# A two-model, four-layer transformer step on one core: five barriered blocks with layer loops become one block with the layers written out

## The chip, the core and the metric

The kernel runs on one core of a Trainium2 chip. A core has five engines with instruction streams of their own: PE (TensorE, matrix products into the eight PSUM banks), DVE (VectorE), ACT (ScalarE), Pool (GpSimd) and SP (which here issues the weight DMAs). They meet only through semaphores: an instruction adds to a semaphore when it is done, and another engine waits until the count has reached a number. DMA engines move data between HBM and SBUF. The time is the device time of one execution in microseconds; the median of three runs is given, and the profile is of one more execution.

## The reference

256 tokens of width 1024 pass two layers of a first kind, two layers of a second kind and a last norm. All is float32.

```python
def first_block(x, ...):
    for l in range(DEPTH):                                            # DEPTH = 2
        x = x + 0.5 * swiglu(rms_norm(x, ffn1_norm[l]), ffn1_w1[l], ffn1_w3[l], ffn1_w2[l])   # d_ff = 2816
        h = rms_norm(x, mix_norm[l])
        z = h @ w_in[l]                                               # 1024 x 6752: q, k, v, gates, latents
        y_na, y_gla, y_mla = neighborhood attention, gated linear attention, latent attention of z
        gt = jax.nn.sigmoid(gates)
        x = x + (gt[0] * (y_na @ w_br_na[l]) + gt[1] * (y_gla @ w_br_gla[l]) + gt[2] * (y_mla @ w_br_mla[l])) @ w_out[l]
        x = x + 0.5 * swiglu(rms_norm(x, ffn2_norm[l]), ffn2_w1[l], ffn2_w3[l], ffn2_w2[l])

def second_block(x, ...):
    for l in range(DEPTH):
        z = rms_norm_2(x, norm_g[l]) @ w_in[l]
        o_a, o_b, o_c = forgetting attention, convolution of 31 taps, sparse attention of z, each times silu(gate)
        x = x + concatenate([o_a, o_b, o_c]) @ w_out[l]
    return rms_norm_2(x, final_g)
```

## The kernel before

**Matrix products.** Each float32 product is three passes of TensorE: high part times high part, high times low, low times high. So every weight is split: ACT copies a unit of raw weights (128 x 2048) to `whi` (line 295, "hi" in the tables), DVE subtracts it from the raw ones to give `wlo` (line 306, "lo"). Activations are split in the same way into `hT_hi` (ACT, line 240) and `hT_lo` (DVE, line 246).

**The ring.** Weight units pass through a ring of three slots (`RING = 3`, class `Ring`, line 251). SP may load unit u when unit u-3 has been split (`lo_ready`), ACT may convert unit u when PE has used unit u-3 (`unit_used >= u - 2`), DVE follows ACT, PE follows DVE. A unit beyond the length of the ring's list isn't converted.

**The norm between parts.** ACT squares x by tiles of 128 tokens (line 203), Pool takes the rsqrt (lines 212, 213), DVE scales (line 219), PE transposes 16 blocks (line 230), ACT and DVE write hT. Then the next part's matmuls start. There are three norms in a layer of the first kind and one in a layer of the second.

**The order of the work.** The feed-forward part (class `FFN`) converts its units in a fixed pattern, with a loop of four rounds on each engine (`FF_LOOP`); its last calls are `r.act_high(act, u0 + FFN_UNITS + 1)` and the same on DVE, which convert the first two units of what follows, where the ring has such units. The mixing part and the second kind of layer run from tables of words, one per engine (`PE1`, `ACT1`, `DVE1`, `PE2`, `ACT2`, `DVE2`), in which each engine does its steps strictly in the order written. In the second kind of layer the output projection is four units, in the order w_out.0, w_out.2, w_out.1, w_out.3 (line 2072); these are units 19, 21, 22 and 23 of 24, unit 20 being `pw`. w_out.3 waits for the third output block: DVE `out.2` (line 2406), ACT `out.2` (line 2210), DVE `out_low.2` (line 2411). DVE's `x_add` (line 2518) adds the projection to x.

**Blocks, loops, barriers.** The program has five blocks, each of which ends with a barrier of all engines: the loads of x and constants; a first-kind layer in a hardware loop over l; a second-kind layer in such a loop; and the last norm. Each layer has its own ring, its own semaphores counted from zero, and ends like this (lines 1608, 2565):

```python
        nc.all_engine_barrier(sems_to_clear=s.numbers())
```

The loops read the layer's weights at addresses that depend on the register l. After each barrier ACT issues the DMA of the norm's gain, SP the first three weight units, and ACT and DVE convert units 0 and 1 around the norm:

```python
                for t in range(NT):
                    norm.act_squares(act, 0, t)
                act.wait_ge(s.params0_in, 16)
                ring.act_high(act, 0)
                for kk in K_ORDER:
                    norm.act_high(act, 0, kk, gain[0])
                ring.act_high(act, 1)
```

## Time and profile before

| | |
|---|---|
| median of 3 runs | 1776.27 us (1771.61 to 1777.88) |
| the profiled execution | 1780.08 us |
| its span, first to last instruction | 1777.7 us |
| mean granted TensorE clock | 0.97 of full |
| busy: PE, PE weight loads, DVE, ACT, Pool | 1694.1, 1515.3, 1026.8, 802.8, 243.0 us |
| instructions | 27325 |
| read from HBM | 271.61 MB |

PE is the matmul, PEld the weight load that runs beside it. Granted clock is the share of full speed (2.4 GHz; half is 1.2 GHz) that the chip allowed TensorE. In the rows by time, the number in square brackets is the idle time of that engine just ahead of the row and what ended it; "issue" means nothing that the profile shows. SPq and ACTq are DMA issues.

### The profile page before, as it was taken

Reading aid. Unit: us, or ns where it says so; the run is one execution under the profiler, and the core shown is the slowest. Engines: PE = TensorE matmul, PEld = TensorE weight load, DVE = VectorE, ACT = ScalarE, POOL = GpSimd, SP = SyncE. Lnnn points to the kernel's source line nnn. Section 1 sums busy time; section 2 is a strip of 40 time slices with the busy share of each in tenths; the row PEclk is TensorE's granted clock in tenths of the full one; section 3 lists DMA queues with packets and bytes.
Section 4 is the critical chain, followed back from the end, with each engine's and each line's share of the span. In section 5 each row is a group of like instructions: output and inputs, shape, how many; then the busy total and the mean of one; then the engine's idle time right before and its main releaser. Section 6 shows DMA issues by size and latency. Waiting matters only on the chain. (4 is left out here: it accounts for less than half of the span.)

```text
span 1777.7 us, 27325 instructions
## 1 busy us (share of the span) xinstructions
PE 1694.1 (95%) x11146; PEld 1515.3 (85%) x11146; DVE 1026.8 (58%) x1162; ACT 802.8 (45%) x1054; POOL 243.0 (14%) x222
## 2 busy tenths in 40 slices
PE   7999999999999996999999999999998899979997
PEld 7999888889989996999978888989997888768785
DVE  4444557665754443444465764764443588736974
ACT  4443456543443343444455653454333545534553
POOL 0000230001000000000041010100000088003930
PEclk9999999999999998999999999999999899988988
DMA  7657454433545553656745342555552652154511
GB/s 228 212 177 221 164 171 140 137 101 119 188 149 185 188 165 104 209 188 194 218 143 181 102 131 72 190 166 180 191 177 81 207 177 79 70 149 155 166 39 75
DMA packets 207751, 275.07 MB, mean 155 GB/s; under 512 B 19014, under 2 KB 168232, under 8 KB 207144
## 3 DMA queue, kind: packets, MB, share of 16 engines
q1 hardware_dynamic: 205800, 272.66, 48.2%
q8 instruction: 70, 1.15, 0.3%
q10 hardware_dynamic: 1856, 1.06, 0.3%
q14 instruction: 25, 0.20, 0.0%
HBM read 271.61 MB, written 1.08 MB: 153 GB/s over the span
## 5 line engine op out<-in xcount | busy, mean ns | idle before, releaser
L306 DVE TENSOR_TENSOR wlo<-raw,whi 128x2048 fp32r<-128x2048 f32 (+1 forms) x258 | 583.9, 2266 | 447.4 <-ACT whi L295 446.5
L295 ACT ACTIVATE whi<-raw 128x2048 fp32r<-128x2048 f32 (+1 forms) x258 | 484.6, 1880 | 430.6 <-PE bank L371 118.7
L371 PE MATMUL bank<-hT_hi,whi 128*128 128x256 f32 x1408 | 401.5, 285 | 6.2 <-DVE hT_lo L246 6.2
L371 PE MATMUL bank<-hT_lo,whi 128*128 128x256 f32 x1408 | 400.8, 285 | 0.0
L371 PE MATMUL bank<-hT_hi,wlo 128*128 128x256 f32 x1408 | 400.7, 285 | 0.0
L371 PEld LDWEIGHTS bank<-hT_hi,whi 128*128 128x128 f32 x1408 | 272.9, 194 | 9.0 <-DVE wlo L306 7.0
L371 PEld LDWEIGHTS bank<-hT_lo,whi 128*128 128x128 f32 x1408 | 272.9, 194 | 1.4
L371 PEld LDWEIGHTS bank<-hT_hi,wlo 128*128 128x128 f32 x1408 | 272.7, 194 | 0.0
L384 PE MATMUL bank<-whi,Y 128*128 128x512 f32 x704 | 223.8, 390 | 0.0
L384 PEld LDWEIGHTS bank<-whi,Y 128*128 128x128 f32 x704 | 132.3, 188 | 26.8
L384 PE MATMUL bank<-wlo,Y 128*128 128x512 f32 x352 | 137.4, 390 | 0.0
L212 POOL TENSOR_SCALAR st<-st 128x1 f32<-128x1 f32 x16 | 5.0, 310 | 962.8 <-ACT X L203 962.8
L760 PE MATMUL bank<-hT_hi,whi 128*128 128x256 f32 x448 | 129.3, 289 | 0.4 <-ACT G L1085 0.4
L760 PE MATMUL bank<-hT_hi,wlo 128*128 128x256 f32 x448 | 126.7, 283 | 0.0
L760 PE MATMUL bank<-hT_lo,whi 128*128 128x256 f32 x448 | 126.7, 283 | 0.0
L1823 PE MATMUL bank<-hT_hi,whi 128*128 128x256 f32 x288 | 87.6, 304 | 10.0 <-DVE hT_lo L246 5.4
L420 ACT ACTIVATE X<-bank 128x512 f32<-128x512 f32 x44 | 26.3, 598 | 156.3 <-PE bank L371 156.3
L760 PEld LDWEIGHTS bank<-hT_hi,whi 128*128 128x128 f32 x448 | 85.7, 191 | 5.5 <-issue 3.8
L760 PEld LDWEIGHTS bank<-hT_lo,whi 128*128 128x128 f32 x448 | 85.8, 192 | 0.1
L1823 PE MATMUL bank<-hT_lo,whi 128*128 128x256 f32 x288 | 85.8, 298 | 0.0
L1823 PE MATMUL bank<-hT_hi,wlo 128*128 128x256 f32 x288 | 85.8, 298 | 0.0
L760 PEld LDWEIGHTS bank<-hT_hi,wlo 128*128 128x128 f32 x448 | 85.8, 191 | 0.0
(382 smaller groups left out, 2866.0 us busy)
## 6 DMA issues: line engine op xcount, KB each, us to landing
raw<-in_ffn_w SPq DMA_DIRECT2D x132, 1024.0 KB, 5.6
raw<-in_w_in SPq DMA_DIRECT2D x80, 1024.0 KB, 5.5
raw<-in_w_out SPq DMA_DIRECT2D x16, 1024.0 KB, 4.9
raw<-in_w_br_na SPq DMA_DIRECT2D x4, 1024.0 KB, 5.2
raw<-in_w_br_mla SPq DMA_DIRECT2D x4, 1024.0 KB, 5.8
raw<-in_w_br_gla SPq DMA_DIRECT2D x4, 1024.0 KB, 5.9
raw<-in_cmp_k_w SPq DMA_DIRECT2D x4, 1024.0 KB, 7.5
raw<-in_cmp_v_w SPq DMA_DIRECT2D x4, 1024.0 KB, 5.5
```

What stands on the lines that cost most here:

```text
L212: chain(pool.tensor_scalar(m["st"][:, 2 + t:3 + t], m["st"][:, t:t + 1], 1.0 / D, EPS, ALU.mult, ALU.add))
L295: act.activation(m["whi"][:, slot, 0:w], m["raw"][:, slot, 0:w], ACT.Copy).then_inc(s.hi_ready, 1)
L306: dve.tensor_tensor(m["wlo"][:, slot, 0:w], m["raw"][:, slot, 0:w], m["whi"][:, slot, 0:w].bitcast(F32), ALU.subtract).then_inc(s.lo_ready, 1)
L371: mm = pe.matmul(B[bank][:, mt * T:(mt + 1) * T], a, b, start=(n == 0 and k == 0), stop=(n == KK - 1 and k == 2))
L384: mm = pe.matmul(B[4 + 2 * t + half][:, :], a, b, start=(start and mt == 0 and k == 0), stop=(last and mt == 1 and k == 2))
L420: act.activation(self.sil(par), B[par][:, :], ACT.Silu).then_inc(s.silu_ready, 1)
L760: mm = pe.matmul(B[bank][:, mt * T:(mt + 1) * T], a, b, start=(kk == 0 and k == 0), stop=(kk == KK - 1 and k == 2))
L1823: mm = pe.matmul(B[bank][:, mt * T:(mt + 1) * T], a, b, start=(n == 0 and k == 0), stop=(n == KK - 1 and k == 2))
```

## The change

The whole program becomes one block. The two layer functions no longer open blocks; they return their five instruction streams (class `Part`), which are called one after the other for layer 0 and 1 of the first kind, 0 and 1 of the second kind and the last norm. l is a number of the compile time, so each layer's code stands on its own. No barrier is left between layers and no semaphore is cleared: class `Past` gives for every semaphore how far the layers before have raised it, and each wait adds that. One ring and one list of 258 units (105 in each layer of the first kind, 24 in each of the second) runs through; the units of a later layer follow those of the one before in the slots, and their first two are converted at the end of the layer before. The gain of the next norm is loaded on SP some way ahead. In the second kind of layer the words `hi.24 hi.25` and `lo.24 lo.25` are new in the tables: units 24 and 25 are the next layer's first two; in the last layer they don't exist. `x_add` now signals after each tile. The identity and mask copies are made once, at the start. The last norm uses the common norm code, its squares start after each tile's x, and its gain goes to KEEP, loaded when that is free.

```diff
@@ program
-        with nc.Fori(0, DEPTH) as l:
-            first_layer(nc, A, mem, l)
-        with nc.Fori(0, DEPTH) as l:
-            second_layer(nc, A, mem, l)
-        final_norm(nc, A, mem, out)
+        s = Signals(nc, ctx, SIGNALS)
+        mem = dict(locals())
+        ring = Ring(mem, s, 2 * RING_WIDTH1 + 2 * WIDTH2, 2 * RING_DMAS1 + 2 * DMAS2)
+        norm = Norm(mem, s)
+        parts = [first_layer(nc, A, mem, s, ring, norm, l) for l in range(DEPTH)]
+        parts += [second_layer(nc, A, mem, s, ring, norm, l) for l in range(DEPTH)]
+        parts.append(final_norm(nc, A, mem, s, norm, out))
...
+            @block.scalar
+            def _(act):
...
+                act.wait_ge(s.x_in, 16)
+                for t in range(NT):
+                    norm.act_squares(act, 0, t)
+                act.wait_ge(s.consts_in, 16)
+                act.activation(ident_r[:, :], C("ident"), ACT.Copy)
+                act.activation(mask_r[:, :], C("causal"), ACT.Copy).then_inc(s.mask_ready, 1)
+                for part in parts:
+                    part.scalar(act, chain)
...
+            @block.gpsimd
+            def _(pool):
+                chain = Chain(pool, s.pool_chain)
+                pool.wait_ge(s.cleared, 1)
+                pool.wait_ge(s.consts_in, 16)
+                for part in parts:
+                    part.gpsimd(pool, chain)
+class Past:
+    def __init__(self, first, second):
+        self.first, self.second = first, second
+    def __getattr__(self, name):
+        return self.first * RAISED1.get(name, 0) + self.second * RAISED2.get(name, 0)
@@ first_layer
+    part, past = Part(), Past(l, 0)
+    n0, U0 = 3 * l, l * len(RING_WIDTH1)
+    UM, UF2 = U0 + FFN_UNITS, U0 + FFN_UNITS + NMIX
+    ffn = [FFN(m, s, ring, 2 * l, U0, n0), FFN(m, s, ring, 2 * l + 1, UF2, n0 + 2)]
...
-                ffn[1].sp(sp, l, A["ffn2_w1"], A["ffn2_w3"], A["ffn2_w2"])
+        ffn[1].sp(sp, l, A["ffn2_w1"], A["ffn2_w3"], A["ffn2_w2"], next_norm)
...
-                act.dma_start(gain[0], layer("ffn1_norm").rearrange("a (p k) -> p (a k)", p=P)).then_inc(s.params0_in, 16)
-                act.wait_ge(m["x_in"], 16)
-                for t in range(NT):
-                    norm.act_squares(act, 0, t)
-                act.wait_ge(s.params0_in, 16)
-                ring.act_high(act, 0)
+        if l:
+            for t in range(NT):
+                norm.act_squares(act, n0, t)
+        act.wait_ge(s.params0_in, 16 * (l + 1))
+        if l == 0:
+            ring.act_high(act, 0)
...
-        nc.all_engine_barrier(sems_to_clear=s.numbers())
+    return part
@@ tables of the second kind of layer
-    turn.12 hi.21 out.1 ln_high hi.22 turn.13 turn.14 hi.23 conv_out out.2
+    turn.12 hi.21 out.1 ln_high hi.22 turn.13 turn.14 hi.23 conv_out hi.24 hi.25 out.2
...
-    lo.21 conv_out lo.22 out_low.1 conv_low out.2 lo.23 out_low.2 x_add.0 x_add.1
+    lo.21 conv_out lo.22 out_low.1 conv_low out.2 lo.23 out_low.2 lo.24 lo.25 x_add.0 x_add.1
@@ second_layer
+    part, past = Part(), Past(DEPTH, l)
+    n0, U0 = 3 * DEPTH + l, DEPTH * len(RING_WIDTH1) + l * len(WIDTH2)
...
+            if step == "pw" and l + 1 < DEPTH:
+                src = A["norm_g_2"][bass.ds(l + 1, 1)]
+                sp.dma_start(gain, src.rearrange("a (p k) -> p (a k)", p=P)).then_inc(s.params0_in, 16)
...
-                ring.act_high(act, 0)
...
-                ring.act_high(act, 1)
-                act.activation(ident_r[:, :], C("ident"), ACT.Copy)
-                act.activation(mask_r[:, :], C("causal"), ACT.Copy).then_inc(s.mask_ready, 1)
...
-                    if t:
-                        ins.then_inc(s.x_ready, 1)
+            ins.then_inc(s.x_ready, 1)
@@ final_norm
+        sp.wait_ge(s.shifted, past.shifted)
+        sp.wait_ge(s.hidT_done, past.hidT_done)
+        sp.dma_start(g, A["final_g_2"].rearrange("(a n) -> a n", a=1).to_broadcast([P, D])).then_inc(s.gain_in, 16)
```

In most other lines of the diff a wait for a number n becomes a wait for `past.<semaphore> + n`.

ACT at the end of the first layer's second feed-forward part, before. Line 420 is the silu, 426 the copy of the hidden block, 203 the squares; the jump at 169 is the layer loop. The squares are the first rows of the block (here of the next one in the code):

```order
248 L295 ACTIVATE whi<-raw 128x2048 [waits unit_used,landed1]
249 L420 ACTIVATE X<-bank 128x512 [waits gated,unit_used]
250 L295 ACTIVATE whi<-raw 128x2048 [waits unit_used,landed2]
251 L426 ACTIVATE Y<-X 128x2x256 [waits unit_used,gated]
252 L651 UNCONDITIONAL_BRANCH
253 L169 REGISTER_ALU [waits barrier_Pool_Activation_PE_DVE_SP_release]
254 L169 COMPARE_AND_BRANCH
255 L171 UNCONDITIONAL_BRANCH
256 L2087 UNCONDITIONAL_BRANCH
257 L2090 ISA
258 L2090 DMA par<-in_norm_g 128x8
259 L203 ACT_TABLE_LOAD
```

The same place in the changed kernel (391 is the conversion, 516 the silu, 522 the copy, 299 the squares, 336 hT_hi):

```order
248 L391 ACTIVATE whi<-raw 128x2048 [waits unit_used,landed1]
249 L516 ACTIVATE X<-bank 128x512 [waits gated,unit_used]
250 L391 ACTIVATE whi<-raw 128x2048 [waits unit_used,landed2]
251 L391 ACTIVATE whi<-raw 128x2048 [waits unit_used,landed0]
252 L522 ACTIVATE Y<-X 128x2x256 [waits unit_used,gated]
253 L391 ACTIVATE whi<-raw 128x2048 [waits unit_used,landed1]
254 L299 ACTIVATE X,st<-x 128x1024 [waits x_ready]
255 L299 ACTIVATE X,st<-x 128x1024 [waits x_ready,sumsq_ready]
256 L336 ACTIVATE hT_hi<-bank,par 128x256 [waits xT_done,params0_in,sumsq_ready]
257 L336 ACTIVATE hT_hi<-bank,par 128x256 [waits xT_done] x3
```

Two conversions have moved ahead of the squares, and barrier, jumps, DMA and table load between them are gone.

ACT at the end of a second-kind layer, before (2205 copies transposed probabilities, 2250 is conv_out, 2210 is out.2):

```order
383 L2205 ACTIVATE X<-bank 128x512 [waits pT_done]
384 L295 ACTIVATE whi<-raw 128x2048 [waits unit_used,landed2]
385 L2250 ACTIVATE Y<-G 128x2x256 [waits o_squared]
386 L2210 ACTIVATE Y<-X 128x2x256 [waits yf_ready]
387 L1735 UNCONDITIONAL_BRANCH
388 L171 REGISTER_ALU [waits barrier_Pool_Activation_PE_DVE_SP_release]
```

And in the changed kernel, the first of the two such layers (2282, 2327 and 2287 are the same three; 391 is the conversion):

```order
623 L2282 ACTIVATE X<-bank 128x512 [waits pT_done]
624 L391 ACTIVATE whi<-raw 128x2048 [waits unit_used,landed2]
625 L2327 ACTIVATE Y<-G 128x2x256 [waits pw_gated]
626 L391 ACTIVATE whi<-raw 128x2048 [waits unit_used,landed0]
627 L391 ACTIVATE whi<-raw 128x2048 [waits unit_used,landed1]
628 L2287 ACTIVATE Y<-X 128x2x256 [waits yf_ready]
629 L299 ACTIVATE X,st<-x 128x1024 [waits x_ready]
```

Between conv_out and out.2 there are now two conversions, units 24 and 25, each with its wait for a slot that PE has used.

## Rows read from the trace of the kernel before

**Rows 1.** The page, busy time of each engine.
```profile
PE 1694.1 (95%) x11146; PEld 1515.3 (85%) x11146; DVE 1026.8 (58%) x1162; ACT 802.8 (45%) x1054; POOL 243.0 (14%) x222
```

**Rows 2.** Windows: stretch, length; busy PE, PEld, DVE, ACT, POOL; clock, DMA.
```profile
497.00:684.00 187.00, 187.00 (x1318) 176.57 (x1319) 89.20 (x62) 73.54 (x59) 0.00 (x0) 1.00 0.49 157
```

**Rows 3.** Timeline, first boundary: start, duration, what, [idle before, ended by].
```profile
691.17 1.28 ACT L203 ACT_TABLE_LOAD   x1 [16.06 <-issue]
...
695.56 3.65 PE L230 MATMUL bank<-consts,X 128*128 128x128 f32 x16 [10.94 <-DVE X L219]
...
702.83 0.55 PE L371 MATMUL bank<-hT_hi,whi 128*128 128x256 f32 x1 [3.61 <-DVE hT_lo L246]
```

**Rows 4.** Timeline, PE at the second and the third boundary.
```profile
1378.64 1.97 PE L230 MATMUL bank<-consts,X 128*128 128x128 f32 x8 [7.47 <-DVE X L219]
...
1384.67 0.36 PE L1823 MATMUL bank<-hT_hi,whi 128*128 128x256 f32 x1 [1.77 <-DVE hT_lo L246]
...
1574.85 1.97 PE L230 MATMUL bank<-consts,X 128*128 128x128 f32 x8 [7.58 <-DVE X L219]
...
1582.76 0.55 PE L1823 MATMUL bank<-hT_hi,whi 128*128 128x256 f32 x1 [3.60 <-DVE hT_lo L246]
```

**Rows 5.** Timeline, PE at a norm inside a block.
```profile
207.70 3.44 PE L230 MATMUL bank<-consts,X 128*128 128x128 f32 x16 [3.03 <-DVE X L219]
211.12 0.76 PE L749 MATMUL bank<-whi,hT_hi 128*128 128x512 f32 x1
```

**Rows 6.** Timeline, second DVE scaling: inside a block, and with Pool beside it.
```profile
208.35 0.75 DVE L219 TENSOR_SCALAR X<-x,st 128x1024 f32<-128x1024 f32 x1 [0.71 <-POOL st L213]
...
1379.21 1.16 POOL L2537 MEMSET G<- 36x1280 f32 x1
1379.30 1.62 DVE L219 TENSOR_SCALAR X<-x,st 128x1024 f32<-128x1024 f32 x1 [0.71 <-POOL st L213]
```

**Rows 7.** Windows of 7 us, PE alone: busy (matmuls), clock, DMA.
```profile
496.82:503.82 7.00, 7.00 (x53) 0.87 0.01 2
...
702.83:709.83 7.00, 7.00 (x44) 0.71 0.50 151
1384.67:1391.67 7.00, 7.00 (x45) 0.76 0.35 53
1582.76:1589.76 7.00, 7.00 (x41) 0.66 0.22 21
1415.32:1422.32 7.00, 7.00 (x46) 0.76 0.78 243
...
530.00:537.00 7.00, 7.00 (x61) 1.00 0.44 156
```

**Rows 8.** Timeline, ACT and DVE at the end of the third layer.
```profile
1551.76 0.63 ACT L2210 ACTIVATE Y<-X 128x512 fp32r<-128x512 f32 x1 [1.90 <-DVE X L2406]
...
1551.65 2.28 DVE L306 TENSOR_TENSOR wlo<-raw,whi 128x2048 fp32r<-128x2048 f32 x1
1553.85 0.69 DVE L2411 TENSOR_TENSOR Y<-X,Y 128x512 fp32r<-128x512 f32 x1
1564.60 1.28 DVE L2518 TENSOR_TENSOR x<-x,bank 128x512 f32<-128x512 f32 x2 [10.06 <-PE bank L2072]
```

**Rows 9.** Timeline, a wait inside the third layer: ACT, then PE.
```profile
1411.03 1.91 ACT L295 ACTIVATE whi<-raw 128x2048 fp32r<-128x2048 f32 x1 [6.08 <-issue]
...
1415.32 0.39 PE L1823 MATMUL bank<-hT_hi,whi 128*128 128x256 f32 x1 [2.46 <-DVE wlo L306]
```

**Rows 10.** Timeline, the end: DVE; and ACT's second square at a norm inside.
```profile
1765.69 1.28 DVE L2518 TENSOR_TENSOR x<-x,bank 128x512 f32<-128x512 f32 x2 [1.44 <-PE bank L2072]
...
1771.99 2.48 DVE L2603 SCALAR_TENSOR_TENSOR X<-x,st,G 128x1024 f32<-128x1024 f32 x2 [5.01 <-DMA G<-in_final_g]
...
206.09 1.06 ACT L203 ACTIVATE X<-x 128x1024 f32<-128x1024 f32 x1
```

**Rows 11.** Timeline, the start: ACT's first conversion.
```profile
10.46 1.91 ACT L295 ACTIVATE whi<-raw 128x2048 fp32r<-128x2048 f32 x1 [2.27 <-DMA raw<-in_ffn_w]
```

More of the change, by code:

```diff
@@ L163, in _ @@
             @block.vector
             def _(dve):
[L165 to L173 removed]
+                chain = Chain(dve, s.dve_chain)
+                dve.memset(st[:, 255:256], -0.5)
+                dve.memset(par[:, 8:768], 0.0).then_inc(s.cleared, 1)
@@ new lines, in _, with sync, tensor, scalar @@
+                dve.wait_ge(s.x_in, 16)
+                dve.wait_ge(s.consts_in, 16)
+                for part in parts:
+                    part.vector(dve, chain)
+            @block.gpsimd
[3 more added lines that the diff above has]
+                pool.wait_ge(s.consts_in, 16)
+                for part in parts:
+                    part.gpsimd(pool, chain)
+class Part:
+    def sync(self, f):
+        self.sync = f
+    def tensor(self, f):
+        self.tensor = f
+    def scalar(self, f):
+        self.scalar = f
+    def vector(self, f):
+        self.vector = f
+    def gpsimd(self, f):
+        self.gpsimd = f
@@ L184, in __getattr__ @@
         return self.named[name]
-    def numbers(self):
-        n = sorted(s.num for s in self.all)
-        assert n == list(range(n[0], n[0] + len(n)))
-        return range(n[0], n[-1] + 1)
+class Past:
[3 more added lines that the diff above has]
+        return self.first * RAISED1.get(name, 0) + self.second * RAISED2.get(name, 0)
 class Norm:
@@ new lines, in final_norm, with _ @@
+def final_norm(nc, A, m, s, norm, out):
+    x, st, X, KEEP = m["x"], m["st"], m["X"], m["KEEP"]
+    part, past, n0 = Part(), Past(DEPTH, DEPTH), 3 * DEPTH + DEPTH
+    g = KEEP[:, 0:D]
+    @part.sync
+    def _(sp):
+        sp.wait_ge(s.shifted, past.shifted)
+        sp.wait_ge(s.hidT_done, past.hidT_done)
+        sp.dma_start(g, A["final_g_2"].rearrange("(a n) -> a n", a=1).to_broadcast([P, D])).then_inc(s.gain_in, 16)
+        for t in range(NT):
+            sp.wait_ge(s.out_ready, t + 1)
+            sp.dma_start(out[0, t * P:(t + 1) * P, :], X[:, t * D:(t + 1) * D]).then_inc(s.out_stored, 16)
+        sp.wait_ge(s.out_stored, 16 * NT)
+    @part.tensor
+    def _(pe):
+        pass
+    @part.scalar
+    def _(act, chain):
+        for t in range(NT):
+            norm.act_squares(act, n0, t)
+    @part.gpsimd
+    def _(pool, chain):
+        for t in range(NT):
+            norm.pool_rsqrt(pool, chain, n0, t)
+    @part.vector
+    def _(dve, chain):
+        dve.wait_ge(s.gain_in, 16)
+        for t in range(NT):
+            dve.wait_ge(s.rs_ready, 2 * n0 + t + 1)
+            dve.scalar_tensor_tensor(X[:, t * D:(t + 1) * D], x[:, t, :], st[:, 4 + t:5 + t], g, ALU.mult, ALU.mult)\
+                .then_inc(s.out_ready, 1)
+    return part
```

3391 lines of the change are left out of this document (1685 added, 1706 removed).

## The prediction

> **What bounds the kernel now.** I read the busy shares first. TensorE has work for 1694.1 of 1777.7 us [rows 1], so only its idle time, and the stretches in which its clock is halved, can be won back by moving work around. Next I asked for the busy time of long stretches. Inside a feed-forward part TensorE is busy 187.00 of 187.00 us, with DVE at 89.20 and ACT at 73.54 [rows 2], so there nothing waits. Then I listed TensorE's instructions by time around the places where one part of the program ends and the next begins, and looked for the idle time printed at their ends. That leaves three kinds of gap: at the ends of the barriered blocks [rows 3, 4], at the norms that stand inside a block [rows 5], and two waits inside each second-type layer, of which one is 2.46 us [rows 9].
>
> A block end costs, from the last matmul of one layer to the first weight matmul of the next (a gap row's start less its idle time is the end of the work before):
> - first to first layer: 695.56 - 10.94 = 684.62 to 702.83, 18.21 us [rows 3]
> - first to second type: 1378.64 - 7.47 = 1371.17 to 1384.67, 13.50 us [rows 4]
> - second to second: 1574.85 - 7.58 = 1567.27 to 1582.76, 15.49 us [rows 4]
>
> A norm inside a block does the same arithmetic (add to x, squares, rsqrt, scale, 16 transposes, hT) and there the weights of the next part have been loaded and split beforehand: 207.70 - 3.03 = 204.67 to 211.12, 6.45 us [rows 5]. The kernel has four such norms, and they look alike. This is the template for what a boundary costs once barrier, loop branch, table load, weight load and split are off the path.
>
> **The change part by part.**
>
> *Barriers and layer loops go, and the ring runs on.* What the boundary then holds is the template. At the first boundary that is 18.21 - 6.45 = 11.76 us less. Before a second-type layer one thing differs: Pool clears G right after its two rsqrt steps (1.16 us), and the second DVE scaling beside it takes 1.62 us instead of 0.75 [rows 6]. Pool's order stays, so I add 0.87 us to the template, 7.32 us. Second boundary: 13.50 - 7.32 = 6.18. Third: 15.49 - 7.32 = 8.17. Together 26.1 us. The first boundary had 10.94 us of idle where the second had 7.47, and ACT sat on "issue" until 691.17 [rows 3]: 3.47 us that no semaphore explains, at a far jump back. The Trainium skill (Runtime: NRT & Kernel Launch, Instruction fetch mechanics) says that a taken branch out of the fetched window stalls until the target has been fetched, and that straight code is streamed. The trace agrees at the first boundary (10.94 against 7.47) and not at the third, which jumps back too and has 7.58. By either reading the jumps between layers are gone.
>
> The conversions that move ahead of the boundary (the "hi" copy on ACT, 1.91 us [rows 11], and the "lo" subtraction on DVE, for two units at each of three boundaries) land in the last units of the layer before. At the end of a feed-forward part the cover is the down projection, where both engines idle, and the template has them already: cost nothing. If the cover were gone, it would be 2 x 1.91 us a boundary.
>
> *The clock after a gap.* The records show full clock over most of the span and half clock after idle TensorE. I count matmuls of the 128x256 form in 7 us: 61 undisturbed; 53 after a norm inside a block; 44, 45 and 41 after the three boundaries [rows 7]. If each boundary becomes a norm, 9 + 8 + 12 = 29 matmul slots of 7/61 = 0.115 us come back, 3.3 us. Bounds: nothing (0), and all of the dips (17 + 16 + 20 slots, 6.1 us); I take 3.3, since the template's row is the nearest.
>
> *The tail of the first of the two second-type layers.* Here the new order costs. On ACT two conversions (units 24 and 25 of the ring, the next layer's first) are put ahead of the last output copy "out.2". Unit 25 may overwrite its slot only when unit 22 has been used, which is w_out.1, the last but one block of the layer's output projection. The last block, w_out.3, needs out.2 and then DVE's "out_low.2". So TensorE ends w_out.1 and waits for: one conversion 1.91 us, the copy 0.63, the subtraction 0.69 [rows 8, 11]. With the usual 0.1 us overlap of neighbours and two hand-overs that is 3.2 us. Before, the subtraction was over at 1553.85 + 0.69 = 1554.54, and TensorE was half through w_out.3 only at 1564.60 [rows 8], so there was no wait. After the gap of 2.46 us at 1415.32 only 46 of 61 matmuls ran in 7 us [rows 7, 9]; a gap of 3.2 us should drop the clock too, 15 x 0.115 = 1.7 us. Together 4.9 us; bounds 0 (no wait) and 3.2 + 2.3 (as after the third boundary, 20 slots) = 5.5. I take 4.9. In the last layer the two conversions don't exist and the price is not paid. The two lo steps behind out_low.2 on DVE take 2 x 2.28 us and then the first addition to x 1.28 us [rows 8], 5.8 in all. w_out.3 lasts twice the time from its half at 1564.60 to the end at 1567.27, 5.3 us, and some 1.7 more at half clock, so both fit under it. The Trainium skill (TensorE: Matmul & The Clock Gate, Architectural detail) calls ACT and DVE strictly first in, first out. The trace agrees: at 1411.03 a conversion stood 6.08 us behind DMA issues of its own queue while its consumer idled [rows 9]. If ACT could let out.2 pass, the sum would be 4.9 us better.
>
> *The end.* Before, the last DVE add to x ends at 1765.69 + 1.28 = 1766.97, and the first output scaling starts at 1771.99, since the gain was loaded only then (its wait is on that DMA) [rows 10]. Now the gain is loaded long before, and tile 0 is normed under the second half of w_out.3. What is left is tile 1's chain: square start to DVE scale start is 208.35 - 206.09 = 2.26 us at a norm [rows 6, 10]; with 0.1 us ahead of it the scale starts at 1769.3 and ends 1.24 later (2.48 for two), at 1770.6, instead of 1774.5. That is 3.9 us; the store behind it is the same.
>
> *The start.* Weights are issued a little earlier, but x, constants and three weight units share the same DMA engines, and the first conversion waited for its weights until 10.46 [rows 11]. The identity and mask copies move onto ACT into this same wait. Bounds from -0.7 us (the issue could move up to just behind the constants) to +0.7 (the two copies if they are not covered). I take 0. The parameters' DMAs, past offsets in the semaphore counts and compile-time addresses are on no path that TensorE waits for.
>
> **Sum.** -26.1 (boundaries) - 3.3 (clock) + 4.9 (tail wait) - 3.9 (end) = -28.4 us. The profiled execution took 1780.08 us, so it becomes 1751.7. The median of the three runs shown is 1776.27, 3.8 us below the profiled one; the same saving gives 1748 us.
>
> **The rivals.**
> - *No tail wait.* Something makes it vanish, for instance out.2 was ready in another order. For: nothing on ACT but order causes it. Against: rows 9, and the count on slot reuse. 1748 - 4.9 = 1743 us.
> - *The first unit comes late.* The barrier's idle time turns into a wait for "wlo" of the next part's first units at all three boundaries. For: at 1415.32 such a wait took 2.46 us. Against: the template, where the same ring shows none. 1748 + 3 x 2.46 = 1755 us.
> - *Slower: the jumps that stay.* Each of the four feed-forward parts keeps a loop with three jumps back, twelve in all. Today none costs TensorE anything (187.00 of 187.00, rows 2). The code around them is laid out anew and twice as long; if each jump back cost what the first boundary's did, 3.47 us, that is 12 x 3.47 = 41.6 us and 1748 + 41.6 = 1790 us. From the ninth such jump (28.4 / 3.47 = 8.2) the kernel is slower than before. Against: the loops' bodies are unchanged and it would take all of them.
> - *It doesn't do what it says.* The counted waits hold the engines as long as the barriers did, for instance a count that asks for more than the layer needs. Then it stays near 1776 us. Against: squares on ACT wait for x alone in the new order.
>
> **Chances.** Forecast 0.72 (own range 1744 to 1753), no tail wait 0.12, late unit 0.10, slower 0.03, no effect 0.03. The range that reaches into the second and third case is 1740 to 1757. A change of 0.3%, 5 us, is about what can be told from none here. Every case but the last two is well past that, so faster 0.94, same 0.03, slower 0.03.
>
> **What the new profile would show.** Idle TensorE ahead of the transposes of about 3.0 us at all boundaries, no table load on the squares, and first weight matmuls about 6.5 us (first boundary) and 7.3 us (the others) behind the last one. A new idle of some 3.2 us on TensorE in the output projection of the third layer, ended by DVE's Y, with an ACT conversion ended just ahead, and none in the fourth layer. About 53 matmuls in the 7 us behind a boundary. The output scaling some 2.3 us behind the last add. I am wrong if the boundaries keep more than 8 us, if the 187 us of a feed-forward part grow, or if w_out.3 starts without a wait.

## The result, and the profile after

The changed kernel takes 1750.39 us (median of 4 runs, 1749.09 to 1750.93) where the kernel before takes 1773.94 (4 runs beside it, 1771.25 to 1777.88): ratio 0.986, 95% interval 0.9843 to 0.9877. In two more comparisons it was at 1746.27 against 1774.49 and at 1749.72 against 1775.82. The prediction, 1748 in 1740 to 1757, holds. The profiled execution fell from 1780.08 to 1750.93 us, 29.2 us; part of that is how the clock fell in one execution, as the experiments show.

The page, of the changed kernel: span, busy time of each engine, and the clock in 40 slices. It answers to [rows 1].

```profile
span 1749.1 us, 26797 instructions
PE 1690.3 (97%) x11146; PEld 1511.1 (86%) x11146; DVE 1025.7 (59%) x1162; ACT 798.1 (46%) x1049; POOL 242.3 (14%) x222
PEclk9999999999999999999999999999999889988998
```

The same 11146 matmuls fill 97% of a shorter span. On ACT 5 of 1054 instructions are gone, 3 of them table loads. Of the 28.6 us that the span lost, TensorE's busy time gives 3.8 (1694.1 to 1690.3, less time at half clock); the rest, 24.8 us, was idle time.

The first boundary (answers to [rows 3]), timeline of ACT and then of PE, with idle time and its end in brackets:

```profile
683.78 1.06 ACT L299 ACTIVATE X<-x 128x1024 f32<-128x1024 f32 x1 [3.56 <-DVE x L603]
...
688.14 1.16 PE L326 MATMUL bank<-consts,X 128*128 128x128 f32 x8 [0.31 <-DVE X L315]
689.88 0.35 PE L467 MATMUL bank<-hT_hi,whi 128*128 128x256 f32 x1 [0.59 <-DVE hT_lo L342]
```

ACT squares the first tile at once when DVE has added it, where it sat on "issue" until 691.17 before. The last matmul ended at 683.64, so the first weight matmul comes 6.24 us behind it (18.20 before). No unit of weights is waited for: the last wait is for hT.

The second and the third boundary (answer to [rows 4]), PE and the DVE scaling that it waits for:

```profile
1359.76 1.16 PE L326 MATMUL bank<-consts,X 128*128 128x128 f32 x8 [3.02 <-DVE X L315]
1362.09 1.97 PE L326 MATMUL bank<-consts,X 128*128 128x128 f32 x8 [1.18 <-DVE X L315]
1364.04 0.55 PE L1906 MATMUL bank<-hT_hi,whi 128*128 128x256 f32 x1
...
1360.42 1.62 DVE L315 TENSOR_SCALAR X<-x,st 128x1024 f32<-128x1024 f32 x1 [0.71 <-POOL st L309]
...
1554.22 1.16 PE L326 MATMUL bank<-consts,X 128*128 128x128 f32 x8 [2.04 <-DVE X L315]
...
1559.31 0.55 PE L1906 MATMUL bank<-hT_hi,whi 128*128 128x256 f32 x1
```

1359.76 - 3.02 = 1356.74 to 1364.04 is 7.30 us (13.50 before), 1552.18 to 1559.31 is 7.13 (15.48 before). The slow second scaling, 1.62 us, is still there.

The tail of the third layer (answers to [rows 8]), ACT, DVE, PE:

```profile
1541.57 1.91 ACT L391 ACTIVATE whi<-raw 128x2048 fp32r<-128x2048 f32 x1 [3.52 <-PE bank L2155]
1543.38 0.61 ACT L2287 ACTIVATE Y<-X 128x512 fp32r<-128x512 f32 x1
...
1544.03 0.69 DVE L2485 TENSOR_TENSOR Y<-X,Y 128x512 fp32r<-128x512 f32 x1 [10.45 <-ACT Y L2287]
...
1544.87 0.47 PE L2155 MATMUL bank<-whi,Y 128*128 128x512 f32 x1 [3.40 <-DVE Y L2485]
```

This is the predicted new wait, 3.40 us. The conversion starts when PE has used a unit, out.2 (L2287) stands behind it, VectorE behind that, and TensorE waits. From 1544.87 to the layer's end at 1552.18 the last block takes 7.31 us.

The end (answers to [rows 10]), DVE:

```profile
1741.05 1.29 DVE L2592 TENSOR_TENSOR x<-x,bank 128x512 f32<-128x512 f32 x2 [1.43 <-PE bank L2155]
1742.26 1.28 DVE L2673 SCALAR_TENSOR_TENSOR X<-x,st,KEEP 128x1024 f32<-128x1024 f32 x1
1744.80 1.29 DVE L2673 SCALAR_TENSOR_TENSOR X<-x,st,KEEP 128x1024 f32<-128x1024 f32 x1 [1.26 <-POOL st L309]
```

The first output tile follows the last addition without a pause; 8.12 us pass from the last matmul to the end (12.02 before).

Windows of PE (answer to [rows 2, 7]): a feed-forward part, then 7 us behind a norm inside a block and behind the three boundaries; busy (matmuls), clock, DMA.

```profile
497.00:683.00 186.00, 186.00 (x1314) 1.00 0.56 181
...
495.80:502.80 7.00, 7.00 (x52) 0.86 0.01 2
689.88:696.88 7.00, 7.00 (x57) 1.00 0.13 15
1364.04:1371.04 7.00, 7.00 (x44) 0.71 0.00 0
1559.31:1566.31 7.00, 7.00 (x47) 0.76 0.00 0
```

Behind the first boundary the clock is full in this profile, but not in each: the same window of e0_after has 0.86. Behind the other two TensorE still runs part of the window at 1.2 GHz (means of 0.71 and 0.76 of 2.4 GHz). The prediction wanted about 53 matmuls in each of the three; they are 57, 44 and 47.

### The profile page after: what moved, and what is told of

Its sections match the earlier page's. It is cut to its first block, busy times and chain, and to the rows that moved or that the text cites. A ratio compares the mean times of both kernels' runs of the same rounds, so it can differ in the third digit from the quotient of the medians.

```text
span 1749.1 us, 26797 instructions
## 1 busy us (share of the span) xinstructions
PE 1690.3 (97%) x11146; PEld 1511.1 (86%) x11146; DVE 1025.7 (59%) x1162; ACT 798.1 (46%) x1049; POOL 242.3 (14%) x222
## 4 chain that ended last, share of the span: by engine, by line
PE 87%; DVE 7%; ACT 3%; ACTq 1%; issue 1%; DMA 0%; POOL 0%; SPq 0%; POOLq 0%; DVEq 0%
PE bank L467 29%; PE bank L480 13%; PE bank L854 9%; PE bank L843 7%; PE bank L1906 5%; PE bank L1039 4%; PE bank L2155 3%; DVE wlo L402 3%; ACT whi L391 2%; PE bank L1123 2%; PE bank L1884 1%; PE bank L2000 1%; PE bank L957 1%; PE bank L982 1%; PE bank L326 1%; PE bank L2058 1%
```

## The experiments

In all of them a boundary is measured from the end of the last matmul of one layer to the start of the first weight matmul of the next, in the profile, and a stretch is what lies between two such gaps. All edits are to the changed kernel unless it says otherwise.

**e0_after and e10_after: the changed kernel again.**

> The changed kernel itself, timed beside its variants. By every theory 1748 to 1753 us, 20 to 27 us below the kernel before. If the excess of the one profiled execution of before (1780.08 against a median of 1774) is chance, the ratio stays at 0.984 to 0.988.

> The changed kernel again, beside the two others. The gaps between last and first matmul at the three boundaries are 6.2 to 6.3, 7.3 and 7.1 us as in its two profiles, the end 8.12 us, and 0.984 to 0.988 of the kernel before. The stretches of work between norms differ from profile to profile by up to 1.2 us each with where the half clock falls.

1746.27 us (1742.91 to 1749.88, 5 runs), 0.9835 of the kernel before (0.9812 to 0.9858); later 1749.72 (1744.82 to 1751.54), 0.9845 (0.9826 to 0.9864). The boundaries of the three profiles agree to 0.03 us: 6.24, 6.27, 6.24; 7.30 each time; 7.13 each time. What differs is the clock. Each execution comes with its mean granted clock, and the five of e0_after lie roughly on a line: 0.977 with 1749.88, 0.979 with 1749.44, 0.980 with 1746.27, 0.981 with 1745.25, 0.983 with 1742.91. A thousandth of clock is worth 1.2 us, and the same program gets between 0.977 and 0.983. A difference of under 3 us between two medians of five runs is within that; it is read from the boundaries and stretches instead.

**e1_order: out.2 ahead of the next layer's units.**

```diff
-    turn.12 hi.21 out.1 ln_high hi.22 turn.13 turn.14 hi.23 conv_out hi.24 hi.25 out.2
+    turn.12 hi.21 out.1 ln_high hi.22 turn.13 turn.14 hi.23 conv_out out.2 hi.24 hi.25
```

> The changed kernel, with ScalarE's out.2 of the second-type layers ahead of the next layer's first two units (hi.24 hi.25) rather than behind them. Theory (ScalarE's two conversions of 1.92 us each hold back the high half that w_out.3 waits for): only the first second-type layer changes, the 3.2 to 3.4 us wait of PE L2155 and the clock dip of 1.7 us after it go, so 4.9 to 5.2 us less than the changed kernel, some 1745.5 us; w_out.3 of the third layer takes 5.5 us again, and the first matmul of the fourth layer stays 7.1 us behind its end. Rival (the two conversions are only moved onto the layer's start, where the next layer's first unit then comes late): the wait at w_out.3 goes but the first matmul of the fourth layer comes up to 3.8 us later, and the time falls by under 1.5 us. Second rival (what w_out.3 waits for is VectorE's lo.23 ahead of out_low.2, not ScalarE): no change.

ACT in the third layer's tail:

```profile
1533.10 0.63 ACT L2287 ACTIVATE Y<-X 128x512 fp32r<-128x512 f32 x1 [1.91 <-DVE X L2480]
1537.80 1.92 ACT L391 ACTIVATE whi<-raw 128x2048 fp32r<-128x2048 f32 x1 [4.07 <-PE bank L2155]
1543.24 1.92 ACT L391 ACTIVATE whi<-raw 128x2048 fp32r<-128x2048 f32 x1 [3.52 <-PE bank L2155]
```

out.2 runs 4.7 us ahead of the first of the two conversions, TensorE has no idle time at w_out.3, and the third layer takes 183.55 us (188.13, 186.96 and 187.79 in the three profiles of the changed kernel): 4.1 us less. The third boundary is 7.31 us, against 7.13 in the changed kernel, so the conversions were not moved onto it; both rivals fall. Not all of the 4.1 us is the order's: 3.40 are the wait; the rest of a layer's length differs from profile to profile, mostly with the clock. e5_unrolled below has the same wait and a third layer of only 182.83 us, for its clock stayed full behind the wait:

```profile
1544.87:1552.18 7.31, 7.31 (x24) 0.77 0.41 76
...
1542.58:1548.27 5.69, 5.69 (x24) 1.00 0.25 21
```

These are windows of PE over the last block of the projection, w_out.3, in the changed kernel and in e5_unrolled. The median, 1744.89 us (1739.19 to 1747.14), is only 1.4 below that of e0_after, less than the 4.9 expected and less than the clock's spread; in its profile a stretch that has nothing to do with the edit (the mixing part of the second layer, 280.27 against 279.3 us) gave 1 us back. That the wait is gone is shown; that the time falls by 4 to 5 us is not.

**e3_no_carry: the first two units of a layer are converted in that layer.** Of the diff, ACT's side; VectorE's mirrors it, and the two calls at the end of the second feed-forward part and hi.24, hi.25 go:

```diff
         act.wait_ge(s.params0_in, 16 * (l + 1))
-        if l == 0:
-            ring.act_high(act, 0)
+        ring.act_high(act, U0)
         for kk in K_ORDER:
             norm.act_high(act, n0, kk, gain[0])
-        if l == 0:
-            ring.act_high(act, 1)
+        ring.act_high(act, U0 + 1)
```

> The changed kernel, but the ring stops at each layer's end: the first two units of every next layer are converted (ScalarE, then VectorE) at the next layer's start, the first behind the squares and scalings, the second behind the normalised input, as in the kernel before; the blocks and barriers are still gone and the loads still run on. Theory A (the gain is the barriers', the conversions lie in ScalarE's and VectorE's idle time at a layer's start): the three boundaries keep their 6.24, 7.30 and 7.13 us to within 0.5 us each, the wait at w_out.3 goes (4.9 us), so 3.4 to 5 us less than the changed kernel, about 1746.5 us. Theory B (carrying the two units over is itself part of the gain): each of three boundaries grows by 1.92 us of ScalarE and up to 2.3 us of VectorE, 2 to 4 us each, together with the 4.9 us back some 1 to 7 us more than the changed kernel.

DVE and PE at the first boundary:

```profile
689.66 2.29 DVE L402 TENSOR_TENSOR wlo<-raw,whi 128x2048 fp32r<-128x2048 f32 x1 [0.28 <-ACT whi L391]
691.87 1.26 DVE L342 SCALAR_TENSOR_TENSOR hT_lo<-bank,par,hT_hi 128x256 fp32r<-128x256 f32 x3
...
692.50 0.36 PE L468 MATMUL bank<-hT_hi,whi 128*128 128x256 f32 x1 [1.91 <-DVE hT_lo L342]
```

The boundaries are 7.38, 7.86 and 7.86 us, 2.4 us more in sum: VectorE's subtraction of 2.29 us stands ahead of the first hT half, and TensorE's idle time there grew from 0.59 to 1.91. Theory A said at most 0.5 each, B at least 2; the truth is 0.6 to 1.1, mostly under the norm. The wait at w_out.3 is gone here too (third layer 182.74 us). Both together should give 2.5 us less; the median is 1746.88 us (1744.11 to 1751.79), 0.6 above e0_after. Carrying the two units over was worth 2.4 us at the boundaries and cost 3.4 us of waiting at the tail, 5 where the clock falls behind the wait.

**e4_busy: matmuls that compute nothing in the norms** (the three constants are 24, 6 and 5).

```diff
+            if n:
+                self.keep_busy(pe, n, (DUMMY0, DUMMY1)[t])
             pe.wait_ge(s.xn_ready, 2 * n + t + 1)
 ...
+        if n:
+            self.keep_busy(pe, n, DUMMY2)
```

> The changed kernel, with 35 matmuls of the 128x128 identity by the 128x256 mask into a bank that nobody reads, in each of the 7 norms behind the first (24 ahead of the first half's transposes, 6 ahead of the second's, 5 behind); they compute nothing that is used. Theory (the half clock after each norm comes of TensorE's idle time in it): the 7 us windows behind the norms, which hold 44 to 58 of the 60 or 61 matmuls of an undisturbed window, all hold 58 or more; some 60 slots of 0.115 us come back, 5 to 7 us in all, about 1745 us. Each norm may pay up to 0.2 us where a filler stands ahead of a transpose. Rival (the half clock is not set by what TensorE does in the gap): the windows stay as they are, and the time rises by 0 to 1.5 us for the fillers.

Windows of 7 us behind an inner norm and the three boundaries:

```profile
495.52:502.52 7.00, 7.00 (x58) 1.00 0.00 0
689.05:696.05 7.00, 7.00 (x57) 1.00 0.13 15
1362.47:1369.47 7.00, 7.00 (x58) 1.00 0.01 2
1551.97:1558.97 7.00, 7.00 (x58) 1.00 0.00 0
```

The clock is full in these four windows, so what TensorE does in the gap sets it. 1740.67 us (1740.01 to 1745.31) is 5.6 below e0_after, as expected (the 1745 us expected is missed, since e0_after itself came out lower). But the count of matmuls, by which the prediction measured the clock, stands at 57 or 58 and not at 61, though no half clock is left. Two of the missing 3 or 4 come of the counting: a window in the middle of a part also counts two matmuls that began before it, one that starts with the first matmul does not. The other one or two are the short waits for the hT halves. And the gain is not where I put it: the six stretches up to the second boundary changed by 0.7 us or less each. Windows of e0_after show why; the first two are gaps, last to first matmul, at an inner norm, the others stretches between gaps, the third layer first:

```profile
203.56:210.23 6.67, 3.64 (x16) 0.74 0.46 158
...
877.25:883.49 6.24, 2.33 (x18) 1.00 0.51 168
...
1363.90:1550.85 186.95, 179.39 (x1100) 0.93 0.40 127
210.23:489.24 279.01, 278.07 (x1770) 1.00 0.44 141
```

The half clock falls largely into the gap itself, where TensorE has little to do, and sometimes it does not come at all. In the stretch behind it the clock is 1.00. The second-type layers are the ones with 0.93: they have idle time of their own (in e0_after 2.1 us at a weight unit and 1.5 us at the transposes in the third, 1.5 and 1.8 us in the fourth). With the fillers the third has

```profile
1362.47:1545.05 182.58, 175.20 (x1102) 0.95 0.41 129
```

and goes from 186.96 to 182.58 us, the fourth from 181.89 to 178.77. That is where the gain is. How fillers in the norm ahead leave more full clock later in such a layer no run shows; e5_unrolled has a third layer as short, 182.83 us, with no filler, so part of it can be how the clock fell in one profile.

**e6_all: e1_order and e4_busy together, and GpSimd's memset later.**

```diff
             norm.pool_rsqrt(pool, chain, n0, t)
+        pool.wait_ge(s.xn_ready, 2 * n0 + 2)
         chain(pool.memset(G[0:36, 4672:5952], 0.0))
```

> The changed kernel with three edits: out.2 ahead of the two conversions (as in e1_order), the filling matmuls in the norms (as in e4_busy), and GpSimd's memset in the second-type layers behind a wait for the second scaling of the norm, so that it no longer runs beside it. The first two: from e4_busy's 1740.7 us, 3.4 us of wait and about 1.7 us of half clock at w_out.3 go. The memset: VectorE's second scaling takes 0.75 us in place of 1.62 in both second-type layers, and the gap from last to first matmul there 6.3 us in place of 7.09 and 6.93, 1.5 us in all. Sum: 1734 us, range 1732 to 1738. Rival (the scaling's 1.62 us is not the memset's): 1735.5 us, and the gaps stay at 7 us. Rival (the wait at w_out.3 comes back elsewhere with the fillers in place): 1738 to 1740 us.

DVE, POOL, PE at the second boundary:

```profile
1357.73 0.75 DVE L316 TENSOR_SCALAR X<-x,st 128x1024 f32<-128x1024 f32 x1 [0.71 <-POOL st L310]
...
1358.54 1.16 POOL L2622 MEMSET G<- 36x1280 f32 x1 [0.85 <-DVE X L316]
...
1353.90 3.04 PE L341 MATMUL bank<-mask_r,ident_r 128*128 128x256 f32 x24
1357.08 1.16 PE L331 MATMUL bank<-consts,X 128*128 128x128 f32 x8
...
1360.43 0.36 PE L1918 MATMUL bank<-hT_hi,whi 128*128 128x256 f32 x1
```

The scaling takes 0.75 us, all three boundaries take 6.37 or 6.38. So the 0.87 us that the prediction added before second-type layers were the memset's, and could be had back. (With the fillers alone, in e4_busy, the second and third boundary take 7.09 and 6.93.) The time is 1735.18 us (1731.38 to 1735.52), 0.9782 of the kernel before (0.9768 to 0.9795): the best version, with the clock at 0.989 or 0.990 in each run. The Trainium skill (SBUF — State Buffer, SBUF: two separate sides) says that VectorE, in a mode that takes two ports, and GpSimd share a port pair as an exclusive lock that is held for a whole instruction. The rows fit it: before, the scaling began 0.09 us behind the memset and ended 0.55 us behind its end [rows 6], 1.62 us in all against 0.75 without the overlap. Which mode the scaling runs in, no run here shows.

**e2_static and e11_static_again: the kernel before, its loops over layers written out, barriers kept.**

```diff
-        with nc.Fori(0, DEPTH) as l:
+        for l in range(DEPTH):
             first_layer(nc, A, mem, l)
```

> The kernel before, its blocks, barriers and cleared semaphores kept, but with the two loops over layers written out, so that no engine jumps back at a layer's end. Theory (the first boundary's 18.20 us from the last matmul to the first hold 3.47 us of a jump back to code that is no longer at hand, beside the 7.47 us that the barrier costs anywhere): the first boundary falls by 3.5 us to about 14.7 us, its transposes starting 7.5 us after the last matmul in place of 10.94; the second (13.50 us) and third (15.48 us) stay; the whole 1770.5 us against 1774, 0.998. Rival (all of the 10.94 us is the barrier's, and it differs for another reason): nothing moves, 1774 us. Second rival (the jump is hidden and the written-out code, twice as long, has to be fetched all the same): the second boundary or the layers themselves grow, above 1775 us.

> e2_static again, with a second profile: the layers written out, barriers kept. Its three boundaries took 13.20, 12.91 and 12.79 us, 7 to 8 us less in sum than in the two profiles of the kernel before, while the medians were 3.8 us apart. Theory (the boundaries are the same in every run, and what the medians lack is given back by the clock's phases in the stretches between norms): 13.2, 12.9 and 12.8 us to within 0.2 us, a time of 1769 to 1772 us, and a stretch sum (work between norms) above that of the first profile's 1574.4 us by 2 to 4 us. Rival (the first profile was lucky at a boundary): one of them is 1 us longer or more.

ACT and PE at the first boundary, and PE at the second (PEq is TensorE's sequencer, here at the barrier):

```profile
686.26 1.06 ACT L203 ACTIVATE X<-x 128x1024 f32<-128x1024 f32 x1 [12.44 <-PEq L1608]
...
689.34 3.65 PE L230 MATMUL bank<-consts,X 128*128 128x128 f32 x16 [6.01 <-DVE X L219]
696.53 0.55 PE L371 MATMUL bank<-hT_hi,whi 128*128 128x256 f32 x1 [3.54 <-DVE hT_lo L246]
...
1371.85 1.97 PE L230 MATMUL bank<-consts,X 128*128 128x128 f32 x8 [5.81 <-DVE X L219]
```

The idle time ahead of the transposes is 6.01, 5.81 and 5.75 us (10.94, 7.47, 7.58 in [rows 3, 4]). There is no table load in it any more: at each boundary of the kernel before ACT loaded a table for 1.28 us ahead of the squares, and here it does so once, at the program's start. Here each turn of a layer loop began with a table load, and the straight code does without. The Trainium skill (ScalarE activation tables: per-element evaluation and per-set limits, Table sets in the compiler and the runtime) says that the back end places table loads block by block, which would do just this; the loads agree (4 at the squares before, 1 here), the placing itself no run shows. Beside the table load, the loop's form cost 3.62 us at the first boundary (6.55 us from the last matmul to ACT's first instruction before, 2.93 here), 0.36 at the second and 0.53 at the third. So the expectation was right on the jump (3.5 us) and wrong that the others would stay, and its time, 1770.5 us, was hit for other reasons. The first matmul comes after 13.20, 12.91 and 12.79 us, in the second profile 13.32, 12.99 and 12.92. Medians: 1770.67 (0.9976, 0.9966 to 0.9986) and 1770.01 (0.9963, 0.995 to 0.9976), 3.8 and 5.9 us below before where the boundaries alone give 7.5. The first profile had a third layer of 180.66 us, the second one of 183.40. The work between norms sums to 1674.4 us in the first (the expectation's 1574.4 is a slip) and 1678.0 in the second, 3.7 more, where the theory named 2 to 4.

**e8_before: the kernel before again.**

> The kernel before once more, with a second profile. The first profile had 1780.08 us where the median is 1774, and boundaries of 18.20, 13.50 and 15.48 us; its comparison with e2_static gave 8.3 us of difference at the boundaries, but the medians differ by 3.8 us only. Theory (the first profile is an unlucky one in the phases of TensorE's clock and in one boundary): the time is 1771 to 1777 us, the first boundary's transposes start 9 to 11 us behind the last matmul, the third boundary takes 13 to 14 us in place of 15.48, and the rest of the difference stands in the stretches between norms as half clock. Rival (the boundaries are the same in every run): 18.2, 13.5 and 15.5 us to within 0.3 us, and e2_static gave something back elsewhere.

1777.00 us (1770.24 to 1779.87, 10 runs), 1.0 of itself (0.9986 to 1.0014). PE at the first boundary:

```profile
694.18 3.65 PE L230 MATMUL bank<-consts,X 128*128 128x128 f32 x16 [10.82 <-DVE X L219]
700.45 0.36 PE L371 MATMUL bank<-hT_hi,whi 128*128 128x256 f32 x1 [2.62 <-DVE hT_lo L246]
```

The boundaries are 17.09, 13.36 and 15.51 us (18.20, 13.50, 15.48 in the first profile). The idle time ahead of the transposes is the same to 0.15 us, the wait for the weights behind it is 1 us shorter at the first. The theory of an unlucky third boundary falls; of its rival, that boundaries repeat to 0.3 us, the second and third hold and the first, 1.1 us shorter, doesn't. The mean of the two sums is 46.6 us.

**e9_late_loads: e3_no_carry, and the load queue waits for x at each boundary.** No barrier, but what a barrier does to the weights. The wait stands at the start of each layer's loads but the first's.

```diff
     def _(sp):
+        sp.wait_ge(s.x_ready, 2 * n0)
```

> e3_no_carry with one thing more undone: the load queue waits at each of the three boundaries for the finished x before it issues the next layer's first weights, as it had to behind the barrier. There is still no barrier. Theory (most of what the boundaries lost is the idle weight queue, not the barrier): x stands 1.3 us behind the last matmul, the load lands 5.6 us later (as at the second boundary of e2_static), the high and low halves and the first hT halves follow in 4.8 us, so the first matmul comes 11.7 us behind the last in place of 7.4, 7.9 and 7.9, and the whole is 12 us above e3_no_carry, about 1759 us; with the barrier it was 12.8 to 13.2 (e2_static), so the barrier itself is 1.1 to 1.5 us a boundary. Rival (the barrier's own waiting is the larger part): the first matmul comes at 9.5 us or earlier, the whole is less than 6 us above e3_no_carry.

ACT and PE at the first boundary:

```profile
688.84 1.91 ACT L391 ACTIVATE whi<-raw 128x2048 fp32r<-128x2048 f32 x1 [4.59 <-DMA raw<-in_ffn_w]
...
683.73 1.16 PE L326 MATMUL bank<-consts,X 128*128 128x128 f32 x8 [2.04 <-DVE X L315]
...
693.62 0.55 PE L468 MATMUL bank<-hT_hi,whi 128*128 128x256 f32 x1 [5.64 <-DVE hT_lo L342]
```

The boundaries are 11.93, 11.85 and 11.76 us against the 11.7 expected, 12.4 us more in sum than e3_no_carry's. The median, 1759.17 us (1757.81 to 1761.48), is 12.3 above that of e3_no_carry, which was timed in another comparison, and 9.4 above e10_after in the same one, where the boundaries (+14.9) and the tail without its wait (about -5) let expect 9.9. The two profiled spans, e9_late_loads and e3_no_carry, lie only 6.0 us apart, since the stretches between norms sum to 6.7 us less in the former; with one profile of each, how much of that is how the clock fell stays open. The transposes start after 2.04 us and TensorE then waits 5.64 us, because the conversion waits for the DMA and the hT halves stand behind the conversion.

**e7_late_gain: the final gain is loaded when x stands.**

```diff
         sp.wait_ge(s.hidT_done, past.hidT_done)
+        sp.wait_ge(s.x_ready, 2 * n0)
```

> The changed kernel, but the final norm's gain vector is loaded only once the last layer's result stands, as the kernel before did it behind its barrier. Theory (of the 3.9 us that the end lost, 2.5 are this load, which took 3.7 us from issue to landing, and 1.4 the barrier): the load is issued at about 1742.4 us of 1749, lands 3.7 us later, the first final multiplication starts at 1746.1 in place of 1742.3 and the second follows it at once, so the time from the last matmul to the end is 10.6 us in place of 8.12, the whole 2.5 us more. Rival (the barrier alone is what went, the load was under it): 8.1 to 8.6 us, no change in the time.

DVE:

```profile
1746.62 2.48 DVE L2674 SCALAR_TENSOR_TENSOR X<-x,st,KEEP 128x1024 f32<-128x1024 f32 x2 [3.76 <-DMA KEEP<-in_final_g]
```

From the last matmul to the end it takes 10.75 us, 2.6 more than 8.12. So of the 3.9 us at the end two thirds were the load, one third the barrier. Its profile fits that of e10_after: the stretches between norms sum to 1679.9 us in both, and the span is 2.5 us longer (1752.3 against 1749.7). The median, 1754.77 us (1751.56 to 1756.33), is further off than that from e0_after's, in another comparison and at clocks of 0.974 to 0.977.

**e5_unrolled: the feed-forward loops written out too.**

```diff
-        with pe.Fori(0, FF_LOOP) as i:
+        for i in range(FF_LOOP):
```

> The changed kernel with the four rounds of every FFN loop written out as well, on all four engines and the load queue. Theory (the loops' jumps back, 12 on each engine, lie under TensorE's work: it was busy 186.00 of 186.00 us from 497 to 683 us): within 1 us of the changed kernel in its stretches between norms. Rival (each jump holds an engine up where no cover is left): the four FFN stretches, 188.5, 187.5, 187.9 and 187.2 us of work, each shorten by 1 us or more, the whole by 4 us or more. Second rival (more code has to be fetched): slower by over 2 us.

A feed-forward part, PE:

```profile
497.00:683.00 186.00, 186.00 (x1315) 1.00 0.57 181
```

1315 matmuls where the changed kernel has 1314, 1747.35 us (1744.17 to 1750.48, 4 runs). The four feed-forward stretches are 188.41, 187.26, 187.64 and 187.84 us, within 1.0 us of those in the three profiles of the changed kernel, on either side. So the twelve jumps cost nothing that shows, and written-out code costs nothing either. The profile's one large difference is the third layer, 182.83 us with the 3.40 us wait still in it: with the same code and the same wait, a third layer can be 4 to 5 us shorter in one profile than in others.

## Why the prediction was right

The boundaries, rebuilt step by step (us, in the profiles; before, e2_static and after as means of 2, 2 and 3):

| kernel | first | second | third | sum | step |
|---|---|---|---|---|---|
| before | 17.65 | 13.43 | 15.50 | 46.6 | |
| e2_static: loops written out | 13.26 | 12.95 | 12.86 | 39.1 | -7.5 table loads, jump |
| e9_late_loads: no barrier either | 11.93 | 11.85 | 11.76 | 35.5 | -3.5 barrier, clearing, blocks |
| e3_no_carry: loads run on | 7.38 | 7.86 | 7.86 | 23.1 | -12.4 restart of the weight queue |
| after: conversions run on | 6.25 | 7.30 | 7.13 | 20.7 | -2.4 conversions |
| e6_all: memset later, fillers, order | 6.37 | 6.38 | 6.38 | 19.1 | -1.6, of which e4_busy has -0.3 |

The size of a step depends on the order in which the steps are taken (see the first point below).

- *Barriers and layer loops, -26.1.* Measured -26.5 between the first profiles of both, -25.9 over all. The template held: 6.45 and 7.32 against 6.24 to 7.30. What the template could not say is what the 26 us are. Taken in the table's order, the largest part is that no weight may be loaded before the barrier is over, and then has to be loaded, split high and split low one after the other (-12.4); the barrier with its clearing, and x signalled by tiles, gives -3.5. That small step doesn't mean a cheap barrier: with late loads TensorE waits for the weights in any case (4.6 to 5.6 us in e9_late_loads). The transposes began 5.8 to 6.0 us behind the last matmul in e2_static and 2.0 in e9_late_loads. A kernel that keeps the barrier but has its weights ready was not run; there the barrier should weigh more, which is argued from these starts and not shown.
- *The jump.* The 3.47 us that I read as a far jump back are 3.62. The profile of before also has instruction packets in the DMA queues there, in the 7 us from 684 to 691, before ACT's first instruction of the new layer at 690.78:

```profile
q14 instruction: 3, 0.02, 1.1%
q8 instruction: 1, 0.02, 0.9%
```

These are queue, packets, MB and the share of 16 DMA engines' time. e8_before has the same four packets. At the third boundary of before there is none until ACT has started (1566 to 1570.8), and at the first of e2_static none either (683 to 688). The other two boundaries had not been clean references, as I took them: each holds a table load of 1.28 us that came with the loop.
- *Conversions at no cost.* Right at the feed-forward ends, where no wait appeared; e3_no_carry shows that behind the boundary they would have cost 0.6 to 1.1 us each, not the 2 x 1.91 of the prediction's bound.
- *The clock, -3.3.* Behind the first boundary the stretch is 1.3 us shorter (188.65 to 187.39), behind the third 1.0 (182.78 to 181.82), against 1.0 and 1.4 that I had put there. The 0.9 us behind the second boundary did not come: 45 matmuls before, 44 after. So the idea that each boundary's window becomes that of an inner norm held at most at the first. The undisturbed 61, from which I took the upper bound, was the wrong measure for a window that starts with the first matmul; e4_busy shows 57 or 58 as the full one. Over the seven stretches beside the third layer the sum did fall by 3.3 us, but 1.1 of it stands where nothing was changed and is the luck of each profile, such as 281.09 against 279 us for one stretch of e8_before. That this term hit its number is luck.
- *The tail of the third layer, +4.9.* The third layer grew from 182.5 to 187.6 us, +5.1. The wait was 3.40 (3.2 predicted), the last block took 7.31 where half of it had taken 2.7 before, so 1.9 us for the clock (1.7 predicted). e1_order shows the cause of the wait. The 1.9 us are less sure: in e5_unrolled, with the same wait, the clock behind it stayed full and the block took 5.69. ScalarE did not let out.2 pass; what the prediction quoted on its queue holds.
- *The end, -3.9.* 12.05 to 8.12, -3.9; e7_late_gain shows 2.6 of it as the load of the gain.
- *The start, 0.* First matmul 15.24 and 15.18 us before, 15.18, 15.08, 15.10 after.
- *The sum, -28.4.* Mean spans 1777.0 to 1749.0, -28.0. The medians gave 23.6, 28.2 and 26.1 in three comparisons, on average 2.4 us less than forecast. The rivals fall: there was a tail wait; no first unit came late (no TensorE wait for wlo at a boundary); the jumps that stay cost nothing; and it did what it said. Of the signs that the prediction named, one more missed beside the 53 matmuls: at the third boundary TensorE was idle 2.04 us ahead of the first transposes and 1.98 ahead of the second, not about 3.0 once.

What stays open: why the jump back cost 3.62 us at the first boundary and 0.53 at the third, which is a jump back too (the instruction packets above stand at the first alone, but for which engine they came, and why only there, the trace doesn't say); and why the medians of e2_static lie 2 to 4 us nearer to before than its boundaries do. A stretch sum that differs by 3.7 us between two profiles of one kernel is large enough for it, but with two profiles of each that is argued, not shown.

## What to carry to other kernels

A norm or a barrier that looks like one gap is a chain of several; compare it with a place in the same kernel that does the same work without the barrier, and the difference is what its removal is worth. Ask first what the barrier keeps from starting, above all the weight loads, before what it costs itself. When work is moved ahead of a boundary, look in each in-order queue for what stands behind it and whom that feeds: here one moved word took a wait of 3.4 us away.

## What the runs showed of the hardware

- A norm's idle gap of 3.0 us ahead of the transposes halves the clock or does not, and no run shows what decides: in the first profile of the changed kernel the 7 us behind it have 0.86 at one norm (gap 3.03 us) and 1.00 at the next one, the first boundary (gap 3.03 us). The wait of 3.40 us at w_out.3 was followed by 0.77 in the changed kernel and by 1.00 in e5_unrolled. With fillers in the norm's gap it was 1.00 in each of the four windows read.
- A kernel's time goes with its mean clock: 1.2 us for each thousandth, 7 us over the five runs of e0_after. Filled gaps raised the clock (0.989 or 0.990 in e6_all) but did not clearly narrow the spread: its five runs lie within 4.1 us, the first four of the changed kernel, all at 0.977, within 1.8.
- In this kernel a layer loop cost a table load on ACT, 1.28 us at each turn: 18 loads in the kernel before, 15 in e2_static and in the changed kernel.
